# Early sums of the output linear's first tile inside the HGRN jobs, and the heads' norm applied by halves

## The diff under test

The first seven chunks of the first tile's products are summed inside the HGRN stage: ScalarE and GpSimd cut the chunks there (`cut_hi`, `cut_lo`), and TensorE sums them in pieces in the last two jobs (`sum_early`). The linear itself begins at chunk 7 for its first tile. Its PSUM banks are those that the HGRN stage uses for the input linears and for `p_kv`, and the next stage keeps them too. The norm is split in three by halves of the tokens, and for the third head the reciprocal is taken in job 6 rather than job 7; the last head's norm goes half by half. The last job's cumulated sums use another buffer, so that they no longer wait for the third head's output, and ScalarE's squares stand behind the exponentials.

```diff
@@ linear: by_chunk
-                        for k in range(kc):
+                        for k in range(summed_chunks, kc):
...
@@ HGRN stage
+        eo_banks = psum(banks_0, "eo_banks", [P, 2, 2, 512])
+        EO_EARLY = DC - 1
...
+            acc1, p_kv = eo_banks[:, early_bank], eo_banks[:, 1 - early_bank]
...
+            def cut_hi(act, c):
+                if c == 0:
+                    act.wait_ge(unit_done, chained)
+                if c >= 4:
+                    act.wait_ge(gs["normed"], 2 * (c - 3))
+                nc.scalar.copy(m_hi[:, c, :], mixed_0[:, c, :]).then_inc(cut_sem["hi"], 1)
+
+            def cut_lo(pool, c):
+                pool.wait_ge(cut_sem["hi"], c + 1)
+                nc.gpsimd.tensor_tensor(m_lo[:, c, :], mixed_0[:, c, :], m_hi[:, c, :].bitcast(F32), ALU.subtract)\
+                    .then_inc(cut_sem["lo"], 1)
+
+            def sum_early(pe, u, chunks, of_hi, of_lo):
...
+                        if u == 1:
+                            pe.wait_ge(gs["states"], JOBS)
...
+                for k in chunks:
+                    for w, x in [(w_hi, m_hi), (w_lo, m_hi)] * of_hi + [(w_hi, m_lo)] * of_lo:
+                        for b, (first, m) in enumerate(ALL):
+                            nc.tensor.matmul(eo_banks[:, (chained + u) % 2, b, 0:m], w[:, k, u * P:(u + 1) * P],
+                                             x[:, k, first:first + m], start=k == 0 and w is w_hi and x is m_hi, stop=False)
...
@@ VectorE, exponents
-                        wait(dve, gs["out"], (n - 1) // 2)
+                        if n < JOBS - 1:
+                            wait(dve, gs["out"], (n - 1) // 2)
+                        else:
+                            dve.wait_ge(gs["q_scaled"], n - 1)
...
@@ VectorE, jobs
                         if n % 2 == 1 and n >= 3:
-                            normalize(n // 2 - 1)
+                            for half in range(2):
+                                gate_out(n // 2 - 1, half)
                         if n + 1 < JOBS:
                             more.upto(step_place(n, "score"))
                             scale_queries(n + 1)
+                        if n % 2 == 0 and n >= 2:
+                            for half in range(2):
+                                invert(n // 2 - 1, half)
+                            for half in range(2):
+                                spread(n // 2 - 1, half)
                     more.rest()
-                    normalize(GLA_H - 1)
+                    for half in range(2):
+                        invert(GLA_H - 1, half)
+                        spread(GLA_H - 1, half)
+                        gate_out(GLA_H - 1, half)
...
@@ ScalarE, jobs
-                        if n and n % 2 == 0:
-                            square_out(n // 2 - 1)
                         if n + 1 < JOBS:
                             logarithm(n + 1)
                             more.upto(step_place(n, "states"))
+                            if n == JOBS - 2:
+                                more.rest()
+                                for c in range(4):
+                                    cut_hi(act, c)
                             exponentials(n + 1)
+                        if n and n % 2 == 0:
+                            square_out(n // 2 - 1)
+                        if n == JOBS - 2:
+                            root(n // 2 - 1, 0)
+                            root(n // 2 - 1, 1)
...
@@ TensorE, jobs
                         write_states(n, 0, 8)
                         more.upto(step_place(n, "states_2"))
+                        if n == JOBS - 2:
+                            more.rest()
+                            sum_squares(n // 2 - 1, 0)
+                            sum_early(pe, 0, range(4), True, False)
+                            sum_squares(n // 2 - 1, 1)
+                        if n == JOBS - 1:
+                            sum_early(pe, 0, range(4, 6), True, False)
+                            sum_early(pe, 0, range(4), False, True)
                         write_states(n, 8, LINKS)
+                        if n == JOBS - 1:
+                            sum_early(pe, 0, range(4, 6), False, True)
+                            sum_early(pe, 1, range(6), True, True)
...
                     sum_squares(GLA_H - 1, 0)
                     sum_squares(GLA_H - 1, 1)
+                    for u in range(2):
+                        sum_early(pe, u, range(6, EO_EARLY), True, True)
...
@@ output linear
-            mixed_cut = cut(mixed_0, m_hi, m_lo, DC)
-            linear("eo", m_hi, m_lo, feature_units(ALL), sums_b["units"](2),
-                   add_residual(ALL, [gates_of(0, 0, 0), gates_of(0, 0, 1)], 2, x_again, sums_b), mixed_cut,
-                   loads=[(x_lat[:], "x", x_again), (x_ctx[0][:], "ctx", x_again)], side=ffn_mods(scope))
+            out_linear = linear("eo", m_hi, m_lo, feature_units(ALL), sums_b["units"](2),
+                   add_residual(ALL, [gates_of(0, 0, 0), gates_of(0, 0, 1)], 2, x_again, sums_b), last_chunk,
+                   loads=[(x_lat[:], "x", x_again), (x_ctx[0][:], "ctx", x_again)], side=ffn_mods(scope),
+                   joined=(scope, eo_banks), summed_chunks=EO_EARLY)
```

More of the change, by code:

```diff
@@ L338, in linear @@
         def linear(name, x_hi, x_lo, units, evac_act=None, evac_dve=None, source=None, ahead=False,
-                   loads=(), side=None, behind=None, joined=None):
+                   loads=(), side=None, behind=None, joined=None, summed_chunks=0):
             n, kc, nt = shapes[name]
@@ L868, in program, with feed_forward @@
         ffn_done = [1]
-        def feed_forward(layer, x_hi, x_lo, segs, residual, source, in_side=None, out_side=(), behind=None, sums=None):
+        def feed_forward(layer, x_hi, x_lo, segs, residual, source, in_side=None, out_side=(), behind=None, sums=None, banks=None):
             T = sum(m for _, m in segs)
@@ L876, in feed_forward @@
             h_lo = sb(weights, f"ffn{layer}_lo", [P, HALF, T], F32R)
-            both = weights, psum(weights, f"f{layer}_acc", [P, 2, 2, 512])
+            both = weights, psum(weights, f"f{layer}_acc", [P, 2, 2, 512]) if banks is None else banks
             if in_side:
@@ L1790, in program @@
         LINKS = CH - 1
+        banks_0 = ExitStack()
+        eo_banks = psum(banks_0, "eo_banks", [P, 2, 2, 512])
+        m_hi = nc.alloc_sbuf_tensor_at("mixed_0_hi", [P, DC, TOK], F32R, offset=places["norm_a_lo"])
+        m_lo = nc.alloc_sbuf_tensor_at("mixed_0_lo", [P, DC, TOK], F32R, offset=places["mixed_0"])
+        EO_EARLY = DC - 1
         with ExitStack() as scope:
@@ new lines, in program @@
+            assert chained % 2 == early_bank
+            eo_tile, eo_split = ring.tile, ring.split
+            cut_done[0] += DC
+            def cut_hi(act, c):
[8 more added lines that the diff above has]
+                    .then_inc(cut_sem["lo"], 1)
@@ new lines, in sum_early @@
+            def sum_early(pe, u, chunks, of_hi, of_lo):
+                w_hi, w_lo = (buf[:, eo_tile % 2, :].rearrange("p (k n) -> p k n", k=DC) for buf in ring.buffers)
+                if of_hi:
+                    pe.wait_ge(cut_sem["hi"], chunks[-1] + 1)
+                    if 0 in chunks:
+                        pe.wait_ge(unit_free, chained)
+                        if u == 1:
+                            pe.wait_ge(gs["states"], JOBS)
+                        pe.wait_ge(hi_ready, eo_split + 1)
+                        pe.wait_ge(lo_ready, eo_tile + 1)
+                if of_lo:
+                    pe.wait_ge(cut_sem["lo"], chunks[-1] + 1)
+                for k in chunks:
[3 more added lines that the diff above has]
+                                             x[:, k, first:first + m], start=k == 0 and w is w_hi and x is m_hi, stop=False)
@@ L1833, in gate_of, with sums_of @@
                 return keep[n // 2 % 2][:, n % 2, :]
+            def sums_of(n):
+                return q_cum[n % 3] if n < JOBS - 1 else q_silu[0]
             def values_of(n):
@@ L1853, in exponents @@
                     def exponents(n):
-                        f, d, x, cum = gate_of(n), n % 2, n % 2, q_cum[n % 3][:]
+                        f, d, x, cum = gate_of(n), n % 2, n % 2, sums_of(n)[:]
                         dve.wait_ge(gla_sem["sigmoid"], n // 2 + 1)
@@ L1877, in scale_queries @@
                         nc.vector.tensor_tensor(q_ref[:, n % 2, :], q_ref[:, n % 2, :], q, ALU.mult)
-                        nc.vector.tensor_tensor(q_cum[n % 3][:], q_cum[n % 3][:], q, ALU.mult).then_inc(gs["q_scaled"], 1)
+                        nc.vector.tensor_tensor(sums_of(n)[:], sums_of(n)[:], q, ALU.mult).then_inc(gs["q_scaled"], 1)
                     def mask_scores(n):
@@ L1907, in chain_states, with invert, spread, gate_out @@
                             nc.vector.engine_nop().then_inc(gs["states"], 1)
[L1909 to L1921, removed]
+                    def invert(h, half):
+                        part = halves(rstd)[half]
```

(80 more changed lines are left out.)

5 lines of the change are left out of this document (3 added, 2 removed).

## The program it belongs to

```python
def gated_head_norm(o, g_raw, gain=None):
    b, h, l, dv = o.shape
    y = rms_norm(from_heads(o), gain) * jax.nn.silu(g_raw.reshape(b, l, h, dv).astype(F32))
    return y.reshape(b, l, h * dv)
...
    o_fw, _ = gla_chunked(q_l, k_fw, i_l, lf_fw, s_fw)
    o_bw, _ = gla_chunked(flip(q_l), flip(k_bw), flip(i_l), flip(lf_bw), s_bw)
    b_lat = gated_head_norm(o_fw + flip(o_bw), p['b_g'], out_g)

    y_lat = jnp.concatenate([a_lat.astype(dt), b_lat.astype(dt)], axis=-1) @ w_out
...
        x = x + m_lat[2] * y_lat
```

## Baseline

| | |
|---|---|
| time before | 3099.55 us median of 3 runs (3096.37 to 3100.83) |
| profiled execution | 3085.75 us, span 3083.9 us, mean granted clock 0.961 |
| TensorE busy | 2858.8 us, 93% of the span |
| VectorE busy | 1327.7 us, 43% |
| ScalarE busy | 1019.1 us, 33% |
| GpSimd busy | 1094.9 us, 36% |

### One profiled run, no edit

One profiled execution on the slowest core, in us unless ns is written; L12 is line 12 of the kernel. 1 busy time (PEld: TensorE's weight loads), 2 busy tenths in 40 slices (PEclk: granted clock), 3 DMA queues, 4 the chain that ended last, 5 costly groups with the idle time before them and its releaser, 6 DMA issues. The chain is left out here.

```text
span 3083.9 us, 38600 instructions
## 1 busy us (share of the span) xinstructions
PE 2858.8 (93%) x15568; PEld 2350.8 (76%) x15568; DVE 1327.7 (43%) x1950; ACT 1019.1 (33%) x1534; POOL 1094.9 (36%) x541
## 2 busy tenths in 40 slices
PE   6889887789999999899999989999899999999998
PEld 3767776668888888779867768888678877886686
DVE  7866655571163116442066236411364555204523
ACT  3235544232211210522244322222334343325432
POOL 1221222112232222554386334444353454241342
PEclk9989988799999999999999999999899999999999
DMA  6400100221143114332342225332210111121121
GB/s 242 149 28 15 48 28 1 109 79 67 64 152 109 54 65 147 116 124 96 109 131 96 94 102 198 136 109 82 84 69 29 42 41 54 43 103 55 48 89 69
DMA packets 48533, 268.10 MB, mean 87 GB/s; under 512 B 5632, under 2 KB 6912, under 8 KB 27776
## 3 DMA queue, kind: packets, MB, share of 16 engines
q1 hardware_dynamic: 48384, 266.02, 24.6%
HBM read 263.90 MB, written 2.10 MB: 86 GB/s over the span
## 5 line engine op out<-in xcount | busy, mean ns | idle before, releaser
L420 POOL TENSOR_TENSOR shared_w_lo<-stage,shared_w_hi 128x2048 fp32r<-128x2048 f32 (+1 forms) x111 | 481.8, 4341 | 972.1 <-ACT shared_w_hi L391 972.1
L582 POOL TENSOR_TENSOR shared_w_lo<-stage,shared_w_hi 128x512 fp32r<-128x512 f32 (+2 forms) x233 | 298.3, 1311 | 614.1 <-ACT shared_w_hi L574 614.1
L391 ACT CAST shared_w_hi<-stage 128x2048 fp32r<-128x2048 f32 (+1 forms) x111 | 193.9, 1748 | 281.8 <-PE f_acc L484 183.2
L906 DVE TENSOR_TENSOR ffn_hidden<-f_acc,ffn_gate 128x512 f32<-128x512 f32 x66 | 37.7, 599 | 397.1 <-PE f_acc L484 389.1
L484 PE MATMUL f_acc<-norm_b_lo,shared_w_hi 128*128 128x512 f32 (+1 forms) x672 | 173.9, 340 | 0.0
L484 PE MATMUL f_acc<-norm_b_hi,shared_w_hi 128*128 128x512 f32 (+1 forms) x672 | 173.9, 340 | 0.0
L484 PE MATMUL f_acc<-ffn_hi,shared_w_hi 128*128 128x512 f32 (+1 forms) x528 | 159.7, 357 | 1.7 <-DVE ffn_lo L910 1.7
L484 PE MATMUL f_acc<-ffn_lo,shared_w_hi 128*128 128x512 f32 (+1 forms) x528 | 159.6, 356 | 0.0
L896 ACT CAST ffn_hi<-ffn_hidden 128x768 f32 (+3 forms) x44 | 32.0, 728 | 335.7 <-DVE ffn_hidden L906 335.7
L649 PE MATMUL two_acc<-norm_f_hi,shared_w_hi 128*128 128x512 f32 (+1 forms) x312 | 129.4, 415 | 9.6 <-DVE norm_f_lo L778 9.0
L574 ACT CAST shared_w_hi<-stage 128x1024 fp32r<-128x1024 f32 (+2 forms) x117 | 114.7, 1023 | 54.2 <-PE last_acc L649 43.8
(11 more groups left out here) (611 smaller groups left out, 6955.1 us busy)
## 6 DMA issues: line engine op xcount, KB each, us to landing
stage<-in_w_f0i SPq DMA_DIRECT2D x22, 1024.0 KB, 4.9
stage<-in_w_f1i SPq DMA_DIRECT2D x22, 1024.0 KB, 4.9
stage<-in_w_rv SPq DMA_DIRECT2D x16, 1024.0 KB, 4.9
mod_slots_a<-in_w_mod SPq DMA_DIRECT2D x24, 512.0 KB, 6.1
stage<-in_w_rqk SPq DMA_DIRECT2D x12, 1024.0 KB, 4.9
mod_slots_f<-in_w_mod SPq DMA_DIRECT2D x24, 512.0 KB, 3.6
mod_slots_e<-in_w_mod SPq DMA_DIRECT2D x24, 512.0 KB, 5.6
stage<-in_w_dqkv SPq DMA_DIRECT2D x12, 1024.0 KB, 4.9
```

The source lines that it names most:

```text
L391: nc.scalar.copy(w_hi[:, slot, 0:size], stage[:, slot, 0:size]).then_inc(hi_ready, 1)
L420: nc.gpsimd.tensor_tensor(w_lo[:, slot, 0:size], stage[:, slot, 0:size], w_hi[:, slot, 0:size].bitcast(F32), ALU.subtract)\
L582: last = nc.gpsimd.tensor_tensor(w_lo[:, index % 2, part], stage[:, index % 2, part], w_hi[:, index % 2, part].bitcast(F32), ALU.subtract)
L906: last = nc.vector.tensor_tensor(hidden[:, s:s + m], res[1][:, b, 0:m], gate[:, s:s + m], ALU.mult)
```

## On the chip

Change in run time: -0.42%.

The changed kernel takes 3085.14 us (median of 15 runs, 3070.97 to 3092.85), the kernel before 3096.9 us (15 runs, the three of the table above among them): the ratio is 0.9958, with a 95% interval of 0.9945 to 0.9971. That is some 13 us (9 to 17), where about 7 were forecast.

The account below looks back on a forecast made before the run. The prediction took TensorE's waits at half clock, from the last HGRN jobs to the output linear's second tile, as what matters. Terms 10.0 - 2.7 + 2.5 - 3 save about 7 us, giving 3092.5 us, range 3084.5 to 3100.5.

Parts of the forecast that it names:

- The last output sum's end: Last HGRN jobs: the last output sum ends at 571 instead of 567.87, 3 us later.
- The clock: Last output sum: if early sums raise the clock to 1.00, it shrinks from 14.9 to about 7.5 us.
- the wait of 7.33 us for the third head's norm: Before the last head's output sum: TensorE's wait of 7.33 us is gone after the change.
- forty early matmuls of "some 9 us": Ahead of the last output sum: forty matmuls of early sums now stand there, some 9 us.
- The clock of the waits ahead of it: TensorE's waits from the last HGRN jobs to the linear's second tile: granted clock 0.50.
- The reciprocals ahead of the last job's mask: Last HGRN job: reciprocals now sit ahead of its mask, counted toward the output sum's later end; no separate size given.
- The last head's norm by halves, with most cuts gone: Between last output sum and output linear: brings the linear's block 2.5 us nearer to that sum's end.
- The second tile behind the reload of x: Output linear: second tile starts some 11.6 us after the block's start, not 21.6, because the residual needs x.
- the cost of 2.7: Output linear's second tile: TensorE idles before it and restarts at half clock, costing 2.7 us.
- 10.0 - 2.7 + 2.5 - 3: Total: second tile's earlier start, half-clock restart, norm by halves, later output sum; about 7 us saved.

## Review

### Why the direction was right and the size too small

**Main cause.** The kernel is faster by 0.42% chiefly because the last two HGRN jobs were reordered, and less because matmuls were moved out of the linear's first tile (the early sums). With the early sums taken out and the rest kept, the kernel took 3081.23 us, ratio 0.9951 (0.9933 to 0.9968), against 0.9958 (0.9945 to 0.9971) for the whole change; in the traces 8.3 of the 11.3 us that the feed forward's first matmul gained were there without any early sum, and 9.6 of 11.2 if every kernel is counted from the third job's scan (its cumulated sums on VectorE), up to which all run the same steps. The output linear's stage started at 572.28 us then, at 573.79 with the whole change, and at 580.73 before.

This holds for the change as it was made, and not for early sums in general. Where the reciprocals of the first three heads stay in their old place, the early sums take the kernel from 3087.01 us (ratio 0.9965, 0.9947 to 0.9983) to 3074.58 us (0.9931, 0.9908 to 0.9954), and the feed forward comes 10.2 us earlier, counted from the third job's scan. With the reciprocals moved forward, as in the change, the early sums bring 1.6 us by the same count.

**What the reordering consists of.** The last job's cumulated sums went to another buffer and ScalarE's squares behind the exponentials, so the last job's scan ran at 515.40 us and not at 522.17, beside the third head's output sum. With only this and the last head's norm by halves, counted from the third job's scan, the last job's scan ran 8.1 us earlier than before, the last output sum began 7.6 us earlier, the stage 10.7 us earlier, and the kernel took 3087.01 us (ratio 0.9965, 0.9947 to 0.9983). Which share belongs to the buffer and which to the squares was not tried. The earlier reciprocals, added to this, brought the feed forward another 0.6 us, which is within the scatter between executions.

**The last output sum's end (the step that failed).** The prediction put it 3 us later than before, at 571; it ended at 563.44, 4.4 us earlier. The clock was forecast well: the sum took 7.8 us at a granted clock of 1.00 (2.4 GHz) instead of 14.9 us at 0.50 (1.2 GHz). Its start was not. The forecast worked on the old timeline: the old start, less the wait of 7.33 us for the third head's norm, plus forty early matmuls of "some 9 us", plus the reciprocals that now stand ahead of the last job's mask. It put at nothing that the other buffer and the moved squares bring the last job's scan forward, by 6.8 us in the traces. That hid the reciprocals: the forty matmuls ran from 546.42 us, beside the 545.66 at which the old wait had begun, and the sum began at 555.65, 2.7 us later than before. And even with the reciprocals' 4.96 us in full the forecast's own terms come to about 567; it gives no reason for the other 4 us up to 571. The error of 7.5 us in this one term is larger than the forecast gain.

**What made the clock rise.** With the second unit's 36 early matmuls put behind the output sum, the sum took 14.9 us again and ended at 564.18 us, beside 563.44 with them in front. Of their 7.5 us in front, 7.1 were paid back by the shorter sum. The trace with them behind is a single one, but the others go the same way: in all four profiled kernels with these matmuls directly ahead the sum ran at 1.00 from its start, and in all four without them it started at 0.50. TensorE was busy almost without a gap from 545.30 us, at half clock until about 550. The Trainium skill, "TensorE: Matmul & The Clock Gate", section "What's actually happening", says that the engine starts throttled and that activity releases the throttle; this trace agrees, with the clock at 1.00 in the sum behind the early matmuls and at 0.50 in the sum without them. That TensorE is busy was not enough by itself: the sum at 0.50 was 14.9 us of matmuls without a gap. The clock of the waits ahead of it, which the forecast took as 0.50 throughout, was 0.77 on average from 541 to 547 us of the kernel before.

**The reciprocals ahead of the last job's mask.** The prediction named them as a cost, and they are, though here the earlier scan hid it. With them put back behind the state chain, beneath the early sums, the mask came 5.2 us earlier and the stage 7.0 us earlier (6.3 and 8.2 counted from the third job's scan), and the kernel took 3074.58 us (ratio 0.9931, 0.9908 to 0.9954).

**The last head's norm by halves, with most cuts gone.** Forecast 2.5 us; from the squares to the stage's start it is 10.35 us (563.44 to 573.79) where it was 12.86 us (567.87 to 580.73). The size is right, and partly by luck: without the early sums, at the clock of before, the same stretch takes 11.08 us, so the halves are worth 1.8 us. In the changed kernel the sums of squares ran at full clock as well (the second root starts 3.52 us after the squares and not 4.99), which the forecast did not count.

**The second tile behind the reload of x.** Forecast 11.6 us behind the stage's start, measured 12.5; before, 21.6. TensorE idled 6.30 us, ended by the evacuation that had waited for x, and restarted at half clock for 5.3 us, about the cost of 2.7 that was forecast. Close, but it was not the last word.

**What came behind it, which the sum left out.** Ahead of the second tile's evacuation VectorE has six products for the modulation. They began 22.8 us after the stage's start before and 18.2 us after it now, so from there on only 4.3 to 4.6 us are left of the 9.1 us that the second tile had gained. With x loaded in two parts the second tile began 7.4 us after the stage's start, but the second tile's evacuation stayed at 32.2 us (31.6 with the whole change), and the kernel took 3088.14 us. With the conditioning vectors landed 8 us after the start as well, the first product still came at 18.1 us, as its weights landed only then: 6.3 MB of transfers fill the stage's first 18 us (busy share 0.92). So 84 of the first tile's 96 matmuls left the stage, which shortened it by 4.4 us (88.15 us to the feed forward without early sums, 83.72 with them), and 3.4 us were paid ahead of it: a net of 1.0 us beside the early reciprocals (1.6 counted from the third job's scan).

**The sum again.** Forecast: 10.0 - 2.7 + 2.5 - 3, about 7. Measured in the traces: 9.1 for the second tile, less 4.8 for restart and products (4.3 left), 2.5 for the norm and 4.4 for the earlier end of the output sum, 11.3 in all. The stage's own part was forecast 3.0 us too good (7.3 against 4.3, mostly for the missing products), the output sum's end 7.5 us too bad. The two errors have opposite signs, so the total came closer than its terms, and that is luck.

### What to carry to other kernels

Work moved into idle gaps is worth what the next bound lets through, so list everything that the receiving and the leaving stage wait for, transfers and the side work of other engines too, before taking the moved time as gain. When a change also removes a wait ahead, redo the timeline from that wait on and do not add terms to the old one. Filler matmuls ahead of a serial piece of TensorE work can pay for themselves through the clock, and once they are there, other engines' long operations belong beneath them and not ahead of the chain that they fill.

### What the runs showed that was not expected

- The output sum, 68 matmuls back to back, mostly kept the clock at which it began: 0.50 throughout in the kernel before, without the early sums and with the second unit's sums behind it, and 1.00 throughout where the second unit's early sums stood ahead of it. That TensorE, busy for all of 14.9 us, stays at half clock was new to me. It need not: in the kernel with neither early sums nor early reciprocals the same sum began at 0.50, was at 0.64 on average from 12.0 to 14.0 us behind its start, and at 1.00 from there on. What decides between the two was not found.
- One of the six products takes 5.45 us instead of 1.29 while GpSimd subtracts the next tile's low weights:

```profile
595.49 5.13 POOL L420 TENSOR_TENSOR shared_w_lo<-stage,shared_w_hi 128x2048 fp32r<-128x2048 f32 x1 [14.44 <-ACT shared_w_hi L391]
...
596.27 5.45 DVE L1071 CUSTOM_DVE_ANT_0 mod_product_b<-mod_slots_b,conds_b,small 128x1024 f32<-128x1024 f32 x1
```

These are rows of the changed kernel in order of time; the product that starts in the subtraction ends 1.1 us after it. In the other kernels too it is the product that starts with a subtraction or within it that is slow: with the conditioning vectors ahead, where the subtraction starts at 594.01, it is the second (594.79, 5.47 us) and not the fourth. The Trainium skill, "GPSIMD Engine Reference", section "1. Specifications", says that GpSimd shares its SBUF interfaces with VectorE and that they contend when VectorE reads two inputs from SBUF; the trace agrees, with 4.2 us lost on the row of products that sets the pace of this stage.
